# Query transposes and index products placed between the channel units of a hybrid block's projection, with smaller edits to the first projection and to the expert loop

## The chip, the cores and the metric

The kernel runs on one core of a Trainium2 chip. The metric is the device time of one execution in microseconds (us). TensorE is written PE in the profile, VectorE DVE, ScalarE ACT, GpSimd POOL and SyncE SP.

## The reference

One decoder layer on 512 tokens of width 1024, all in float32:

```python
xn = rms_norm(h, norm1_g)
b_gate, c_gate, xt, q, k, v, qi, ki, wi, ga, gb = split(xn @ w_in)
y_a = b_gate * causal_conv3(c_gate * xt)                    # 8 channel groups
q, k = partial_rope(rms_norm(q)), partial_rope(rms_norm(k)) # 8 heads, 2 kv heads
qi, ki = partial_rope(qi), partial_rope(ki)                 # 8 index heads of 64
# for each block of 128 queries:
iscore = sum_h wi[h] * relu(qi[h] @ ki.T * IDX_SCALE)       # causal
sel = top_k(iscore, 128)                                    # 128 of up to 512 keys
y_b = softmax attention over the selected keys
h = h + (sigmoid(ga) * y_a + sigmoid(gb) * y_b) @ w_o
hn = rms_norm(h, norm2_g)
# PEER: for each token and each of 8 heads, 16 of 128 x 128 experts:
eidx, g = two-level top-16 of hn @ peer_wq against two sets of 128 keys
h = h + sum_{head,k} g * gelu(hn . peer_u[eidx]) * peer_v[eidx]
```

The first block of 128 queries sees 128 keys at most and selects 128, so for it the causal mask alone decides; its index scores are not used.

## The kernel before, in words

Each engine has its own program, written out by hand in the order in which it runs; semaphores join them. Nothing is scheduled by a planner. The work falls into three stages.

**Token projections.** `w_in` comes in units of 512 KB through four slots of SBUF. SP fetches a unit as soon as TensorE has finished with the slot (`w_used`), ScalarE rounds it to its high part (`split_weights`, L837), GpSimd (for the first four units VectorE) forms the low part (L1115, `w_ready`), and TensorE multiplies in three passes (`split_product`, L500 to L502). Four token groups of 512 columns come first (`TOK_KINDS`: index queries qi, keys and values kv, queries q0 and q1), four units each, and between qi and kv one unit for the index key (`U_KI`). In the first of them TensorE works block by block of 128 tokens (`first_projection`), since the blocks of x arrive and are normalized one after another. VectorE normalizes and rotates each group (`token_group`), TensorE transposes it (`token_turns`, L576), ScalarE copies the result out (`turns_out`, L911).

**Index scores and channel units.** After the last token group TensorE transposes q0 and then computes 24 index products, 8 heads for each of the blocks 1 to 3 (L611), with 256, 384 and 512 keys. ScalarE applies relu (L937, two buffers), VectorE multiplies by the head's weight and adds (L1270, L1273). Only then come 40 channel units of 24 matmuls each (`channel_products`, ScalarE copies out at L948): five for each of 8 channel groups, with the short convolution on VectorE (`short_conv`, L1281 to L1286). VectorE meanwhile handles q1 (`token_group`), and selects the keys of blocks 1, 2 and 3 by 16 rounds of top-8 (L1297, L1298). After unit 24 TensorE computes the first block's attention scores, after unit 32 it transposes its probabilities (which wait for VectorE at L1347), after unit 36 it multiplies by the values. The output projection of block 0, its norm and its expert queries follow.

**Expert loop.** 512 rows, 16 for each of 32 iterations (4 blocks of tokens by 8 heads). GpSimd gathers one row per token, 128 x 8 KB, into a ring of 8 slots (L1141). VectorE forms the dot product (L1519), ScalarE the gelu (L1068), the product with the router's weight (L1071) and a diagonal matrix of it (L1079), TensorE adds the second half of the row through that matrix (L804), which frees the slot. Some rows of iterations 4 and 5 (`BY_DVE`) are added by VectorE instead (L1498). Between the rows of iterations 0 to 13 the engines do side work for the blocks 1 to 3: attention (`side`), output projection (L764, 12 matmuls a unit), norm (L1378), the expert queries (`side_query`, L778) and key scores (`side_keyscore`, L787). VectorE handles each pair of rows as a group, which `gelu_groups` says; the next iteration's routing (L1433 to L1477) stands between the pairs.

## Time and profile before

| | |
|---|---|
| median of 3 runs | 1769.39 us (1766.31 to 1770.75) |
| profiled execution, device time | 1767.12 us |
| its span, first to last instruction | 1765.2 us |
| PE, DVE, ACT, POOL busy | 86%, 67%, 37%, 44% of the span |
| mean granted TensorE clock | 0.972 |
| HBM read | 599.65 MB, 341 GB/s over the span |

The profile shows each engine's instructions with their start, their duration and what ended the idle time before them. A matmul's stated duration runs longer than its distance to the next, since matmuls are pipelined: for the three-pass matmuls 0.39 us stated, 0.23 us apart. Where the text speaks of the cost of matmuls it goes by distances.

### The profile page before, as it was taken

What the parts mean: (1) busy time and instruction counts of PE and PEld (TensorE: products, weight loads), DVE (VectorE), ACT (ScalarE), POOL (GpSimd) and SP (SyncE); (2) the same over time, 40 slices, a digit from 0 to 9 for tenths busy, and PEclk for the clock granted to TensorE, in tenths of its full rate; (3) what the DMA queues carried; (4) which work ended last, traced back from release to release, by engine and by line L of the source; (5) the groups of instructions that cost most, each with busy time, mean ns of one, the idle gap of its engine ahead of it and who ended that gap; (6) DMA issues with size and microseconds to landing.
All of it is one profiled execution on the core that took longest, in us unless ns stands there. A gap on an engine that the chain in (4) does not pass through costs nothing.

```text
span 1765.2 us, 18239 instructions
## 1 busy us (share of the span) xinstructions
PE 1518.1 (86%) x4604; PEld 816.1 (46%) x4604; DVE 1179.1 (67%) x2818; ACT 647.8 (37%) x1794; POOL 769.5 (44%) x572
## 2 busy tenths in 40 slices
PE   7989999989899996899999987777777777778776
PEld 6867888857455443444444442333332323333332
DVE  4369973326788777566666766666677777666666
ACT  4344333313688323333333333333333333333333
POOL 1432444403444433344443444555555545545552
PEclk9999999999999998999999999999999999999999
DMA  4221222278999999989999999999999999999998
GB/s 164 84 72 60 95 95 91 88 296 324 421 411 397 418 411 365 399 342 420 419 419 417 387 415 421 422 421 416 418 423 422 421 421 418 418 392 422 422 422 366
DMA packets 94152, 602.59 MB, mean 341 GB/s; under 512 B 10369, under 2 KB 12801, under 8 KB 28545
## 3 DMA queue, kind: packets, MB, share of 16 engines
q0 software_dynamic: 73728, 536.90, 73.9%
q1 hardware_dynamic: 20352, 64.88, 10.4%
q8 instruction: 27, 0.44, 0.1%
q14 instruction: 45, 0.36, 0.1%
HBM read 599.65 MB, written 2.10 MB: 341 GB/s over the span
## 4 chain that ended last, share of the span: by engine, by line
PE 19%; DMA 17%; DVE 12%; issue 9%; POOL 2%; ACT 2%; DVEq 0%; POOLq 0%; ACTq 0%
DMA arena<-in_uv,eidx 17%; PE banks L804 14%; DVE arena L1519 4%; PE banks L778 4%; POOL arena L1141 2%; ACT ireg L1079 1%; DVE topi L1436 1%; DVE ireg L1437 1%; DVE topi L1443 1%; DVE kiT L1473 1%; DVE ireg L1466 0%; DVE ireg L1470 0%; DVE kiT L1433 0%; DVE kiT L1440 0%; PE banks L787 0%
## 5 line engine op out<-in xcount | busy, mean ns | idle before, releaser
L804 PE MATMUL banks<-arena,ireg 128*128 128x512 f32 x2000 | 946.8, 622 | 217.0 <-ACT ireg L1079 214.8
L1141 POOL DMA_INDIRECT arena<-in_uv,eidx x512 | 638.8, 1248 | 754.0 <-PE banks L804 544.3
L804 PEld LDWEIGHTS banks<-arena,ireg 128*128 128x128 f32 x2000 | 379.1, 197 | 761.0 <-issue 409.6
L1519 DVE CUSTOM_DVE_ANT_0 arena<-arena,tokmaj 128x1024 f32<-128x1024 f32 x384 | 463.9, 1225 | 269.9 <-DMA arena<-in_uv,eidx 266.6
L1068 ACT ACTIVATE kiT<-kiT 128x2 f32<-128x2 f32 (+1 forms) x258 | 52.4, 203 | 766.6 <-DVE kiT L1519 766.3
L1115 POOL TENSOR_TENSOR w_lo<-arena,w_hi 128x1024 fp32r<-128x1024 f32 x53 | 129.1, 2436 | 221.0 <-ACT w_hi L837 221.0
L1519 DVE CUSTOM_DVE_ANT_0 arena<-arena,xn 128x1024 f32<-128x1024 f32 x128 | 154.0, 1224 | 70.3 <-DMA arena<-in_uv,eidx 69.9
L1079 ACT ACTIVATE ireg<-cst,kiT 128x128 f32<-128x128 f32 x500 | 171.7, 387 | 11.0 <-PE banks L804 10.3
L500 PE MATMUL banks<-x_hi,w_hi 128*128 128x512 f32 x328 | 128.7, 392 | 0.0
L502 PE MATMUL banks<-x_hi,w_lo 128*128 128x512 f32 x328 | 127.7, 389 | 0.0
L501 PE MATMUL banks<-xn_lo,w_hi 128*128 128x512 f32 x328 | 127.6, 389 | 0.0
L1071 ACT ACTIVATE kiT<-kiT 128x1 f32<-128x1 f32 x512 | 123.1, 287 | 8.6 <-ACT kiT L1068 0.2
L837 ACT ACTIVATE w_hi<-arena 128x1024 fp32r<-128x1024 f32 x57 | 60.4, 1061 | 152.9 <-DMA arena<-in_w_units 152.9
L778 PE MATMUL banks<-arena 128*128 128x384 f32 x256 | 85.0, 486 | 0.0
L501 PEld LDWEIGHTS banks<-xn_lo,w_hi 128*128 128x128 f32 x328 | 61.6, 188 | 13.2 <-issue 0.5
L500 PEld LDWEIGHTS banks<-x_hi,w_hi 128*128 128x128 f32 x328 | 61.6, 188 | 13.2 <-issue 0.5
L502 PEld LDWEIGHTS banks<-x_hi,w_lo 128*128 128x128 f32 x328 | 61.6, 188 | 12.7
L778 PEld LDWEIGHTS banks<-arena 128*128 128x128 f32 x256 | 48.1, 190 | 34.0 <-issue 4.1
L1068 ACT ACT_TABLE_LOAD x43 | 55.2, 1283 | 0.8
L500 PE MATMUL banks<-w_hi,x_hi 128*128 128x512 f32 x128 | 51.5, 402 | 3.0 <-DVE xn_lo L1185 2.9
L502 PE MATMUL banks<-w_hi,xn_lo 128*128 128x512 f32 x128 | 50.6, 395 | 0.0
L501 PE MATMUL banks<-w_lo,x_hi 128*128 128x512 f32 x128 | 50.5, 395 | 0.0
(175 smaller groups left out, 1289.7 us busy)
## 6 DMA issues: line engine op xcount, KB each, us to landing
arena<-in_w_units SPq DMA_DIRECT2D x105, 512.0 KB, 3.4
arena<-in_uv,eidx POOLq DMA_INDIRECT x512, 11.8
tokmaj<-in_x SPq DMA_DIRECT2D x4, 512.0 KB, 7.0
arena<-in_x SPq DMA_DIRECT2D x1, 1536.0 KB, 11.4
out_h<-arena SPq DMA_DIRECT2D x1, 1536.0 KB, 5.3
vreg<-in_keys_t SPq DMA_DIRECT2D x8, 128.0 KB, 12.2
arena<-in_rows SPq DMA_DIRECT2D x1, 512.0 KB, 9.6
arena<-in_x SPq DMA_DIRECT2D x1, 512.0 KB, 5.3
```

Of the source, the lines that this page charges most:

```text
L500: pe.matmul(out, w[0], x[0], start=first, stop=False)
L501: pe.matmul(out, w[0], x[1], start=False, stop=False)
L502: return pe.matmul(out, w[1], x[0], start=False, stop=last)
L778: ins = pe.matmul(banks[:, a, 0:SB], w[:, k, :], hn_full[:, k, P:], start=(k == 0), stop=(k == KC - 1))
L804: ins = pe.matmul(banks[:, 4 + 2 * (blk % 2) + s, :], diag[:, n % DIAGS, :], slots[:, slot(k), D + s * 512:D + (s + 1) * 512], start=(head ...
L837: act.activation(hi, full, ACT.Copy).then_inc(w_split, 1)
L1068: act.activation(gel[:, ks[0]:ks[-1] + 1], dots[:, ks[0]:ks[-1] + 1], ACT.Gelu).then_inc(gel_done, 1)
L1071: act.activation(wts[:, k:k + 1], gel[:, k:k + 1], ACT.Copy, scale=gprob[:, i % 2, k:k + 1]).then_inc(wts_done, 1)
L1079: act.activation(diag[:, n % DIAGS, :], ident, ACT.Copy, scale=wts[:, k:k + 1]).then_inc(diag_done, 1)
L1115: pool.tensor_tensor(lo, full, hi.bitcast(F32), ALU.subtract).then_inc(w_ready, 1)
L1141: pool.indirect_dma_start(slots[:, slot(k), :], None, uv, bass.IndirectOffsetOnAxis(eidx[:, i % 2, k:k + 1], 0)).then_inc(row_in[slot(k)], 16)
L1519: dve.tensor_tensor_reduce(out=slots[:, slot(k), 0:D], in0=slots[:, slot(k), 0:D], in1=token, scale=1.0, scalar=0.0, op0=ALU.mult, op1=ALU ...
```

## The change

- The index queries of block 0 are no longer computed, transposed or rotated. The blocks are taken in the order 1, 2, 3, 0 (`FIRST_ORDER`), and the first projection covers three blocks; `U_KI`, which needs all four, waits for block 0.
- The four transposes of q0 and of q1 and the 24 index products are no longer three stretches of their own. One transpose follows each of the channel units 1 to 4 (q0) and 16 to 19 (q1); two index products follow each of the units 3 to 6 (block 1), 11 to 14 (block 2) and 20 to 23 (block 3). The 24 units stand written out, without a loop. The first of them now waits for the last copy of the q1 projection.
- VectorE's order follows: its part of q1 ahead of all index sums, and the selection for block 3 behind the first block's score maxima and ahead of its probabilities.
- ScalarE takes the square root for the q0 norm ahead of a weight unit instead of behind it.
- In the expert loop every row is a group of its own (`gelu_groups`). Rows 1, 6 and 12 of iteration 5 go back from VectorE to TensorE, while rows 4, 9 and 14 stay (`BY_DVE`). Two of the three gain products of the second norm move a quarter of an iteration back. In iteration 6 the two first `side_query` calls stand a quarter apart instead of together, each with its key score a quarter behind it.

```diff
+FIRST_ORDER = tuple(range(1, NT)) + (0,)
+WOVEN = 24
+Q0_TURN, Q1_TURN = 1, 16
+INDEX_FROM = (None, 3, 11, 20)
-BY_DVE = ((), (), (), (), (1, 4, 6, 9, 12, 14), (1, 4, 6, 9, 12, 14))
+BY_DVE = ((), (), (), (), (1, 4, 6, 9, 12, 14), (4, 9, 14))
...
+        def index_pair(n):
+            for b in range(1, NT):
+                if INDEX_FROM[b] <= n < INDEX_FROM[b] + IH // 2:
+                    h = 2 * (n - INDEX_FROM[b])
+                    return [(b, h), (b, h + 1)]
+            return []
         def gelu_groups(i, j):
-            return [[2 * j], [2 * j + 1]] if i == ITERS - 1 and j >= 6 else [[2 * j, 2 * j + 1]]
+            return [[2 * j], [2 * j + 1]]
...
+                first_product(3, 1)
                 turn_first(3)
-                first_product(3, 1)
                 for q in range(4):
-                    for b in range(2, NT):
-                        first_product(q, b)
+                    first_product(q, 2)
...
-            pe.wait_ge(tp_out, NT * len(TOK_KINDS))
-            channel_products(0, 20)
-            token_turns("q1")
-            channel_products(20, 4)
+            pe.wait_ge(tp_out, NT * len(TOK_KINDS) - 1)
+            for n in range(WOVEN):
+                channel_product(0, n)
+                if 0 <= n - Q0_TURN < 4:
+                    token_turn("q0", n - Q0_TURN)
+                if 0 <= n - Q1_TURN < 4:
+                    token_turn("q1", n - Q1_TURN)
+                for b, h in index_pair(n):
+                    index_product(b, h)
...
                         if i == I_QUERY:
                             for a in range(2):
-                                if q == 2:
+                                if q == 2 + a:
+                                    side_keyscore(r, 0, a)
+                                if q == 1 + a:
                                     side_query(r, 0, a)
-                                if q == 3:
-                                    side_keyscore(r, 0, a)
...
-                    for b in range(1, NT):
+                    gained(resid[:, 1, :], 0, g2row, xn_tok[:, 1, :])
+                if g == G_TURN:
+                    for b in range(2, NT):
                         gained(resid[:, b, :], b - 1, g2row, xn_tok[:, b, :])
```

On TensorE, before, the index products stand in one run behind the transposes of q0 (L576, x3 the last three of four), each waiting for the relu of the last but one:

```order
L576 MATMUL banks<-cst,arena 128x128 [waits tt_out]
L576 MATMUL banks<-cst,arena 128x128 x3
L611 MATMUL banks<-kiT,ireg 128x256 [waits pad_set,part_out,tt_out]
L611 MATMUL banks<-arena,ireg 128x256
L611 MATMUL banks<-kiT,ireg 128x256 [waits id_relu]
L611 MATMUL banks<-arena,ireg 128x256 [waits id_relu]
```

And now, on ScalarE, around the channel units 3 to 6 (L976 copies a unit out, L935 a transpose of q0, L947 is the relu, L859 the rounding of a later weight unit):

```order
L976 ACTIVATE arena<-banks 128x512 [waits w_used]
L935 ACTIVATE arena<-banks 128x512 [waits tt_done]
L947 ACTIVATE arena<-banks 128x256 [waits id_done] x2
L859 ACTIVATE w_hi<-arena 128x1024 [waits w_in0]
L976 ACTIVATE tokmaj<-banks 128x512 [waits w_used]
L935 ACTIVATE arena<-banks 128x512 [waits tt_done]
L947 ACTIVATE arena<-banks 128x256 [waits id_used,id_done] x2
L859 ACTIVATE w_hi<-arena 128x1024 [waits w_in1]
L976 ACTIVATE arena<-banks 128x512 [waits cv_done,w_used]
L947 ACTIVATE arena<-banks 128x256 [waits id_used,id_done] x2
```

A relu that waits for VectorE (`id_used`) now stands ahead of the rounding of a weight unit and of the next copy-out; before, all relus stood ahead of the first channel unit.

On VectorE the stretch from the index sums of block 3 (L1307 to L1312) on now reads as follows; L1318 to L1323 are a short convolution, L1381 to L1384 the first block's maxima, and the 16 rounds of selection for block 3 stand behind the last row shown and ahead of the probabilities. Before, all three index sums stood ahead of q1, and all three selections ahead of `short_conv(1)`:

```order
L1307 TENSOR_SCALAR maskreg<-arena,wi 128x512 [waits id_relu,cv_done]
L1310 SCALAR_TENSOR_TENSOR maskreg<-arena,wi,maskreg 128x512 [waits id_used,id_relu] x7
L1312 TENSOR_TENSOR maskreg<-maskreg,cst 128x128 [waits id_used]
L1318 TENSOR_TENSOR arena<-arena 128x512 [waits cp_out,ch_dve]
L1319 TENSOR_SCALAR arena<-arena,par 128x512 [waits ch_dve]
L1321 SCALAR_TENSOR_TENSOR arena<-arena,par 128x512 [waits ch_dve] x2
L1322 TENSOR_TENSOR arena<-arena 128x512 [waits ch_dve]
L1323 TENSOR_TENSOR arena<-arena 128x512 [waits ch_dve]
L1381 TENSOR_TENSOR arena<-banks,cst 128x512 [waits s_done,cv_done]
L1383 TENSOR_REDUCE st<-arena 128x4 [waits ch_dve]
L1384 TENSOR_TENSOR arena<-arena,st 128x512 [waits ch_dve]
```

In iteration 6 of the expert loop, on TensorE, before (behind row 11; L778 are the two queries, L804 the rows, two matmuls each):

```order
L804 MATMUL banks<-arena,ireg 128x512
L778 MATMUL banks<-arena 128x384 [waits q_out,st_in2,hn_out]
L778 MATMUL banks<-arena 128x384 x7
L778 MATMUL banks<-arena 128x384 [waits q_out,st_in3]
L778 MATMUL banks<-arena 128x384 x7
L804 MATMUL banks<-arena,ireg 128x512 [waits diag_done]
```

and now, at the same place (L800 is the second query, L809 the key score of the first; the first query stands four rows ahead of this):

```order
L826 MATMUL banks<-arena,ireg 128x512
L809 MATMUL banks<-vreg,kreg 128x128 [waits k_out,q_out,key2_in0]
L809 MATMUL banks<-vreg,kreg 128x128 x2
L800 MATMUL banks<-arena 128x384 [waits q_out,st_in3]
L800 MATMUL banks<-arena 128x384 x7
L826 MATMUL banks<-arena,ireg 128x512 [waits diag_done]
```

## Rows read from the trace of the kernel before

**Rows 1.** The page: what the DMA engines moved in 40 equal slices of the span.

```profile
GB/s 164 84 72 60 95 95 91 88 296 324 421 411 397 418 411 365 399 342 420 419 419 417 387 415 421 422 421 416 418 423 422 421 421 418 418 392 422 422 422 366
```

**Rows 2.** Busy time by stretch: PE, PEld, DVE, ACT, POOL, then PEclk, DMA share, GB/s.

```profile
520.00:560.00 40.00, 39.93 (x153) 22.18 (x152) 33.89 (x99) 31.70 (x77) 17.54 (x15) 1.00 0.99 396
...
640.00:680.00 40.00, 34.54 (x78) 14.85 (x76) 29.51 (x58) 13.18 (x36) 13.66 (x12) 0.92 0.98 389
680.00:720.00 40.00, 29.83 (x78) 13.41 (x78) 32.78 (x79) 18.68 (x53) 15.50 (x14) 0.86 0.95 382
720.00:760.00 40.00, 35.72 (x98) 18.38 (x97) 25.07 (x66) 12.03 (x38) 11.26 (x11) 0.91 0.92 355
760.00:800.00 40.00, 37.82 (x105) 18.66 (x104) 24.55 (x64) 12.63 (x38) 17.05 (x16) 1.00 0.94 375
...
1120.00:1160.00 40.00, 31.23 (x66) 12.21 (x65) 28.91 (x72) 13.41 (x45) 20.20 (x16) 0.96 1.01 422
```

**Rows 3.** Timeline of PE, q0's transposes and the index products: start, duration, instruction.

```profile
120.60 3.53 PE L576 MATMUL banks<-cst,arena 128*128 128x128 f32 x16 [3.08 <-DVE arena L1222]
123.93 0.79 PE L611 MATMUL banks<-kiT,ireg 128*128 128x256 f32 x2
...
128.82 0.70 PE L611 MATMUL banks<-kiT,ireg 128*128 128x256 f32 x2 [1.65 <-ACT arena L937]
...
144.65 0.39 PE L501 MATMUL banks<-xn_lo,w_hi 128*128 128x512 f32 x1
```

**Rows 4.** Timeline of PE, q1's transposes between channel units.

```profile
253.27 1.03 PE L576 MATMUL banks<-cst,arena 128*128 128x128 f32 x8
...
255.51 0.48 PE L500 MATMUL banks<-x_hi,w_hi 128*128 128x512 f32 x1
```

**Rows 5.** Timelines of SP, POOL and PE around the fifth weight unit.

```profile
33.06 5.76 SPq L390 DMA_DIRECT2D arena<-in_w_units  x3
...
37.44 2.40 POOL L1115 TENSOR_TENSOR w_lo<-arena,w_hi 128x1024 fp32r<-128x1024 f32 x1 [35.20 <-ACT w_hi L837]
...
27.38 1.09 PE L494 MATMUL banks<-cst,tokmaj 128*128 128x128 f32 x8 [0.24 <-DVE tokmaj L1164]
...
40.87 0.39 PE L500 MATMUL banks<-x_hi,w_hi 128*128 128x512 f32 x1
```

**Rows 6.** Timeline of ACT, the copy-out of the q1 projection.

```profile
116.54 2.06 ACT L900 ACTIVATE arena<-banks 128x512 f32<-128x512 f32 x4
```

**Rows 7.** Timeline of DVE: q1, the three selections, a convolution.

```profile
146.37 2.29 DVE L1241 TENSOR_TENSOR arena<-arena 128x2048 f32<-128x2048 f32 x1
...
164.09 0.42 DVE L1297 MAX8 mx<-maskreg 128x8 f32<-128x256 f32 x1
...
180.18 0.56 DVE L1297 MAX8 mx<-maskreg 128x8 f32<-128x384 f32 x1
...
207.21 0.69 DVE L1297 MAX8 mx<-maskreg 128x8 f32<-128x512 f32 x1
...
233.51 0.69 DVE L1281 TENSOR_TENSOR arena<-arena 128x512 f32<-128x512 f32 x1
...
239.96 0.69 DVE L1281 TENSOR_TENSOR arena<-arena 128x512 f32<-128x512 f32 x1
```

**Rows 8.** Timelines of DVE and PE in the expert iterations 6 and 7.

```profile
737.94 1.23 DVE L1427 COPY arena<-banks 128x384 f32<-128x384 f32 x2 [9.21 <-PE banks L787]
...
712.91 7.13 PE L804 MATMUL banks<-arena,ireg 128*128 128x512 f32 x16 [0.40 <-ACT ireg L1079]
...
746.28 6.70 PE L804 MATMUL banks<-arena,ireg 128*128 128x512 f32 x8 [4.28 <-ACT ireg L1079]
```

**Rows 9.** Timeline of ACT, two pairs of rows behind each other.

```profile
533.61 0.20 ACT L1068 ACTIVATE kiT<-kiT 128x2 f32<-128x2 f32 x1
...
534.82 0.19 ACT L1068 ACTIVATE kiT<-kiT 128x2 f32<-128x2 f32 x1
```

**Rows 10.** Timeline of POOL, the first gather.

```profile
408.42 1.09 POOL L1141 DMA_INDIRECT arena<-in_uv,eidx  x1 [56.06 <-issue]
```

More of the change, by code:

```diff
@@ L893, in copy_out @@
                         act.wait_ge(tt_done, TURN0[TOK_KINDS[g - 2]] + TURNS[TOK_KINDS[g - 2]])
-                    if g == 0 and b == 0:
+                    if g == 0 and b == 1:
                         act.wait_ge(n_sq, NT)
@@ L1287, in short_conv, with keep_best @@
                 dve.wait_ge(cv_done, 4 + m + 1)
-            for b in range(1, NT):
-                if b == NT - 1:
-                    dve.wait_ge(tt_done, TURN0["q1"])
-                    link.then(dve.memset(u_pad[:, :, 0:CONV_K - 1], 0.0))
-                    short_conv(0)
+            def keep_best(b):
                 for _ in range(TOPK_KEYS // 8):
@@ L1299, in _ @@
                 link.then(dve.tensor_scalar(masks[b], masks[b], TAKEN / 2, MASKED, ALU.is_gt, ALU.mult))
+            index_sum(1)
+            dve.wait_ge(tt_done, TURN0["q1"])
+            link.then(dve.memset(u_pad[:, :, 0:CONV_K - 1], 0.0))
+            short_conv(0)
+            keep_best(1)
+            short_conv(1)
+            index_sum(2)
+            keep_best(2)
+            short_conv(2)
+            index_sum(3)
+            short_conv(3)
             def att_max(n, probs, free):
@@ L1333, in heads_of @@
                 return ap[:, 4 * t:4 * t + 4, 0:P]
-            for m in range(1, 5):
-                short_conv(m)
             for t in range(2):
```

187 lines of the change are left out of this document (101 added, 86 removed).

## The prediction

> **What bounds the kernel now.** I read the page first, for what the transfers do over the whole span [rows 1]. Each slice is 44 us. In the first eight slices the DMA engines move under 165 GB/s; from the tenth on they move mostly 410 to 423. So there are two kernels in one. In the second, a row of the gather is 128 x 8 KB = 1.05 MB, 2.5 us at 422 GB/s, and 512 of them are 1272 us that nothing in this change shortens. The slices at 365, 399 and 342 are the exception. Next I read busy time by stretch [rows 2]: from 640 to 800 us the engines moved 389, 382, 355 and 375 GB/s. Against the 422 of a settled stretch that is 3.1 + 3.8 + 6.4 + 4.5 = 17.8 us of transfer time lost, and 2.5 us more in 520 to 560. These losses are the only part of the loop that edits of it can win back.
>
> The first stage is bounded by TensorE. Its timeline is an unbroken row of matmuls 0.23 us apart, with one large hole in it [rows 3]: the last projection matmul ends at 117.5, the transposes of q0 start at 120.60 (3.08 us idle, VectorE is late with q0), and the channel units run at their pace from 144.65 - 0.23 = 144.4 on. That is 26.9 us for 16 transposes and 24 index products. In the loop's troubled stretch I read the chain of waits, and then both timelines [rows 8]: TensorE idles 4.28 us before 746.28, because VectorE idled 9.21 us before 737.94 for TensorE's key score.
>
> **The change, part by part.** All sums are against the profiled execution, 1767.12 us.
>
> *Index products and q0's transposes in between.* The transposes cost 255.51 - 253.27 = 2.24 us where TensorE runs them without a hole [rows 4]. (After the 3.08 us hole the same 16 took from 120.60 to 123.93, 3.33 us: TensorE comes back from such a hole at half pace for a while.) The index products 5 to 24 took from 128.82 to 144.4, 15.6 us; the first four took 4.9 us with two waits in them, and have the shape of the next four, which take 0.59 us each [rows 3]: 2.4 us. So 2.24 + 15.6 + 2.4 = 20.2 us of TensorE's time stay, and 26.9 - 20.2 = 6.7 us go. This holds if no woven product waits. It waits for the relu of the product two before, which is the last pair's, 5.5 us ago; the relu waits for VectorE. VectorE's work up to there: q1 (146.4 to 164.1 before, some 18 us [rows 7]), begun at about 117, ends near 135 and the first pair comes after unit 3, near 140. Then it has 5.5 us per pair and needs 1.0 to 1.6 us. Block 1's selection (164.1 to 180.2, 16 us) and two convolutions (6.5 us each, 233.51 to 239.96) lie between the pairs of units 6 (near 162) and 11 (190); ready near 192, needed by the second pair at 197. Block 2's (180.2 to 200.7, 20.5 us) ends near 233, the next pair comes near 248. So the cover is 5 us at the tightest place, and I cost the waits at nothing. Gone, each late microsecond there stalls ScalarE's queue (the relu stands ahead of the rounding of a weight unit), but that unit is needed three units, 16 us, later.
>
> *The first channel unit's new wait.* It now needs all copies of the q1 projection. ScalarE ends them at 118.60 [rows 6], TensorE would be free at 117.5: +1.2 us with the semaphore. Before, the transposes lay over it.
>
> *Block 0's index queries.* 24 matmuls of 0.227 us, 5.4 us, leave TensorE. But the index key's unit behind them must be there. Its chain: TensorE frees the slot, SP issues at 33.06, GpSimd's low part starts at 37.44 and takes 2.40, ready at 39.84: 6.8 us [rows 5]. Now the slot is freed after 6 + 6 matmuls and 8 transposes from 27.15 on (the end of the run before the turn at 27.38): 27.15 + 1.4 + 0.9 + 1.4 = 30.9. Ready at 31.1 + 6.8 = 37.9 instead of a start at 40.87: 3.0 us are won, the rest becomes a hole of 3 us from 34.9 on. The hole of 3.08 us cost 3.33 - 2.24 = 1.1 us behind it, so this one is taken at the same. The smaller transposes and copies of qi: 0.2 us. Net -2.1.
>
> *Square root ahead of a unit.* It wins VectorE 5 us on q0, whose lateness no longer bounds anything: nothing beyond the hole already counted.
>
> *Late selection for block 3.* 207.21 to 233.5, 26.3 us [rows 7], now starts behind the first maxima. By the sums above unit 23 and its pair end near 270, the convolution 278, the maxima (two times three operations of 0.7) 282, the selection 308.5, the probabilities 312 to 313; TensorE wants them after unit 31, near 316. Cover 3 to 5 us, cost nothing; gone, TensorE waits one for one, and the values' matmuls behind it.
>
> So the stage before the loop should end 6.7 - 1.2 + 2.1 = 7.6 us earlier, and everything in the loop starts that much earlier.
>
> *The loop.* Where transfers are the bound (all of it from about 1064) an earlier freed slot buys nothing. Where TensorE is the bound, what counts is its work. Three rows given back cost it 3 x 1.75 us (four rows in 7.13 [rows 8]), two of them in the stretch where it has no hole; in return the slot of row 12 comes free some 4 us sooner, since VectorE adds a row only behind the next pair. From 684 VectorE carries the chain (gain products, dot products, routing); its sum is unchanged. Then TensorE: behind the row at 719.9 come two queries, four rows and the key scores, 18 us until VectorE goes on at 737.94. Split, the first query comes before four rows instead of behind them, but TensorE has no hole there in either order, so the last key score ends at the same time. Behind it, single rows start the next matmul one dot product (1.2 us) sooner; the hole of 4.28 us shrinks to about 3, and the eight matmuls behind it, 6.70 us at half pace against 3.6, lose part of the 3.1 us extra. I take -3 for the loop, with ends of +6 (the three rows, and the wait at ScalarE below in part) and -15 (most of the 17.8).
>
> Sum: 1767.1 - 7.6 - 3 = 1756.5. The median of the runs shown stands 2.3 us above the profiled one, so the forecast for a median is 1758.5.
>
> **The rivals.**
>
> *B, the loop recovers.* Spread queries and single rows free the slots evenly, and 640 to 800 fills up. For it: the holes of 4 to 8 us that TensorE has there all wait for a pair of rows. Against: in 720 to 760 it is 35.7 of 40 busy and the work is the same. Worth up to 15: 1767.1 - 7.6 - 15 + 2.3 = 1747.
>
> *C, slower: ScalarE in iterations 0 to 3.* A pair takes 534.82 - 533.61 = 1.21 us [rows 9]. As two singles, the gelu (0.20) and the hop behind it come twice and nothing of one row lies over the other's wait: 0.2 to 0.55 more per pair. In 520 to 560 ScalarE is 31.7 of 40 busy and TensorE 39.9 [rows 2]; its eight pairs per 40 us make that up to 36.1. If the rows' chain through ScalarE is what TensorE waits for there, the extra stands on the path in each of 32 pairs: up to 17.6 us, 1767.1 - 7.6 + 17.6 + 2.3 = 1779. It decides from 0.25 us per pair on (8 us). Against: while TensorE is full the diagonals are made ahead. The Trainium skill, "ScalarE: Activation LUTs", section "What ACT_TABLE_LOAD costs", has an ACTIVATE at 186 ns plus 0.833 ns per element of a lane, so that a gelu of one column costs what one of two costs. By it the 254 added gelus would take 47 us of ScalarE over the loop.
>
> *D, no change: a cover breaks.* The index sums or block 3's selection come late and TensorE waits in the woven units or after unit 31. Each sum of VectorE above has 3 to 5 us of cover; 8 us late in one place gives 3 to 5 us of wait, and with a loop at 0: 1767.1 - 3.5 + 2.3 = 1766. The same time comes out if the transfers of the loop swallow the earlier start, which nothing in the slices suggests.
>
> **How the numbers follow.** Forecast 0.57 (1753 to 1763 by itself), B 0.20, C 0.09, D 0.14. A change below 0.3%, 5.3 us, can hardly be told from none. Faster: the forecast, B and a little of D, 0.79. Same: most of D, 0.12. Slower: C, 0.09. The range leaves out C and the far end of B: 1746 to 1768.
>
> **What would show it.** The first gather issued 7 to 8 us earlier than 408.42 [rows 10]; the index key's product at about 38 with a hole of 3 us before it; 24 units with transposes and products in them in about 153 us and no wait of TensorE for a relu; the probabilities of the first block ready before unit 31 ends; in the loop, 355 GB/s at the place of 720 to 760 nearly as it is, and no stretch before 600 below 396. The prediction is wrong if TensorE waits for VectorE in the woven units, if block 3's selection ends behind unit 31, or if the loop is longer or more than 8 us shorter than before.

## The result: 1749.6 us, a gain nearly twice the forecast's

The changed kernel takes **1749.64 us** (median of 4 runs, 1748.25 to 1753.26), the kernel before, run beside it, 1767.85 us (1764.52 to 1770.75). The ratio is 0.989, with a 95% interval of 0.9873 to 0.9906: 18 us, or 1.1%, where 1758.5 us had been forecast, a gain of 0.6%. The sign is right, and the time lies in the range, which reached from hardly any gain to one of 23 us. The size is wrong. Both halves gave more than their terms: the stage ahead of the loop 10 to 13 us where 7.6 had been forecast, the expert loop about 7 to 9 where it had been 3.

The page of the changed kernel, what the DMA engines moved in 40 slices of the span:

```profile
span 1746.5 us, 18305 instructions
GB/s 165 97 85 85 84 85 84 97 313 365 421 414 388 418 414 400 367 384 420 417 420 417 410 415 421 422 421 422 421 422 421 421 422 421 412 399 422 422 421 347
```

Two things differ from [rows 1]. The loop starts sooner (313 and 365 where 296 and 324 stood), and two dips are shallower: the slice that had 342 now has 384, and the slice of 387 far behind it now has 410. The same by stretches of the changed kernel (busy time of PE, PEld, DVE, ACT, POOL, then PEclk, DMA share, GB/s):

```profile
520.00:560.00 40.00, 38.74 (x150) 21.58 (x149) 32.94 (x96) 34.36 (x84) 17.30 (x15) 1.00 0.97 385
...
640.00:680.00 40.00, 32.57 (x70) 13.74 (x69) 26.20 (x59) 16.29 (x44) 16.39 (x15) 0.93 0.97 394
680.00:720.00 40.00, 36.77 (x113) 18.73 (x112) 26.82 (x56) 19.75 (x59) 15.21 (x13) 0.99 0.93 367
720.00:760.00 40.00, 36.91 (x100) 18.23 (x99) 25.09 (x67) 15.65 (x47) 14.20 (x14) 0.96 0.95 376
760.00:800.00 40.00, 39.60 (x110) 19.65 (x109) 28.46 (x70) 16.71 (x49) 19.74 (x17) 1.00 1.01 420
...
960.00:1000.00 40.00, 39.18 (x108) 19.31 (x107) 28.67 (x73) 18.41 (x55) 18.72 (x16) 1.00 1.00 410
```

Beside [rows 2], 760 to 800 went from 375 to 420 GB/s, while 520 to 560 fell from 396 to 385 with ScalarE at 34.36 us busy instead of 31.70.

**The first stage.** TensorE's timeline of the changed kernel (start, duration, instruction, in brackets the idle time before it and what ended it), with the places that the prediction named:

```profile
36.85 0.50 PE L512 MATMUL banks<-x_hi,w_hi 128*128 128x512 f32 x1 [2.81 <-POOL w_lo L1149]
37.19 0.40 PE L513 MATMUL banks<-xn_lo,w_hi 128*128 128x512 f32 x1
37.42 0.39 PE L514 MATMUL banks<-x_hi,w_lo 128*128 128x512 f32 x1
...
114.96 0.50 PE L512 MATMUL banks<-x_hi,w_hi 128*128 128x512 f32 x1 [1.26 <-ACT arena L924]
...
126.02 0.60 PE L588 MATMUL banks<-cst,arena 128*128 128x128 f32 x4
126.38 0.48 PE L512 MATMUL banks<-x_hi,w_hi 128*128 128x512 f32 x1
...
137.87 0.60 PE L588 MATMUL banks<-cst,arena 128*128 128x128 f32 x4
138.31 0.60 PE L626 MATMUL banks<-kiT,ireg 128*128 128x256 f32 x2
138.74 0.59 PE L626 MATMUL banks<-arena,ireg 128*128 128x256 f32 x2
138.98 0.58 PE L512 MATMUL banks<-x_hi,w_hi 128*128 128x512 f32 x1
```

and POOL's, the first gather:

```profile
395.37 1.09 POOL L1175 DMA_INDIRECT arena<-in_uv,eidx  x1 [54.85 <-issue]
```

The index key's product starts at 36.85 instead of 40.87 [rows 5], 4.0 us earlier, with a hole of 2.81 us before it. The new wait of the first channel unit is 1.26 us. The woven turns and products run with no wait: 126.38 - 126.02 = 0.36 us for a turn (four matmul records), 1.1 us for a turn and two products. The first matmul behind them takes a longer step than the usual 0.23 us: 0.32 behind a turn, 0.42 behind products with 256 keys. From the first channel unit (114.96) to the first block's scores (265.47) the 24 units with all that is woven in take 150.5 us, where about 153 had been forecast. The first gather is issued at 395.37 instead of 408.42 [rows 10], 13.1 us earlier, where 7 to 8 had been forecast.

**The loop.** TensorE's waits over the whole span (total, times, longest), first of the changed kernel, then of the kernel before:

```profile
PE banks L826 <- ACT ireg L1113: 191.0, 191, 4.0
```

```profile
PE banks L804 <- ACT ireg L1079: 214.8, 152, 7.6
```

More waits, but shorter ones. At the key scores in iteration 7 of the changed kernel, DVE and then PE:

```profile
724.38 0.56 DVE L1473 COPY arena<-banks 128x384 f32<-128x384 f32 x1 [6.29 <-PE banks L809]
```

```profile
724.18 3.60 PE L826 MATMUL banks<-arena,ireg 128*128 128x512 f32 x8
730.87 0.70 PE L826 MATMUL banks<-arena,ireg 128*128 128x512 f32 x1 [3.09 <-ACT ireg L1113]
```

VectorE's wait for the key score is 6.29 us instead of 9.21, TensorE's behind it 3.09 instead of 4.28 [rows 8]. That is the hole that the forecast saw shrink to about 3, nearly to the number. It is only a small part of what the loop gained: at the last gather the changed kernel is 20.0 us ahead, 6.9 more than at the first. By the first gather of each iteration it is 13.1 us ahead at the start of the loop, only 9.1 at iteration 7, 16.7 at iteration 8 and 21.8 at iteration 16, and from there on it stays at 19.4 to 21.9.

### The profile page after: what moved, and what is told of

It reads as the page before. It is cut to its first block, busy times and chain, and to the rows that moved or that the text cites. A ratio compares the mean times of both kernels' runs of the same rounds, so it can differ in the third digit from the quotient of the medians.

```text
span 1746.5 us, 18305 instructions
## 1 busy us (share of the span) xinstructions
PE 1523.7 (87%) x4588; PEld 808.0 (46%) x4588; DVE 1169.3 (67%) x2815; ACT 770.4 (44%) x2050; POOL 781.3 (45%) x572
## 4 chain that ended last, share of the span: by engine, by line
PE 22%; DMA 19%; DVE 15%; issue 9%; ACT 2%; POOL 1%; DVEq 0%; POOLq 0%; ACTq 0%
DMA arena<-in_uv,eidx 19%; PE banks L826 15%; DVE arena L1565 5%; PE banks L800 4%; PE banks L786 2%; POOL arena L1175 1%; DVE ireg L1483 1%; DVE topi L1482 1%; DVE topi L1489 1%; ACT ireg L1113 1%; DVE kiT L1519 1%; DVE ireg L1512 1%; DVE ireg L1516 1%; DVE kiT L1486 1%; DVE kiT L1479 1%
## 5 line engine op out<-in xcount | busy, mean ns | idle before, releaser
L826 PE MATMUL banks<-arena,ireg 128*128 128x512 f32 x2012 | 962.4, 624 | 194.7 <-ACT ireg L1113 191.0
L1175 POOL DMA_INDIRECT arena<-in_uv,eidx x512 | 651.0, 1271 | 733.6 <-PE banks L826 503.6
L1102 ACT ACTIVATE kiT<-kiT 128x1 f32<-128x1 f32 x512 | 102.9, 201 | 597.4 <-DVE kiT L1565 595.9
L1113 ACT ACTIVATE ireg<-cst,kiT 128x128 f32<-128x128 f32 x503 | 202.0, 402 | 34.3 <-PE banks L826 15.4
L1105 ACT ACTIVATE kiT<-kiT 128x1 f32<-128x1 f32 x512 | 150.8, 295 | 16.7
L512 PE MATMUL banks<-x_hi,w_hi 128*128 128x512 f32 x328 | 132.4, 404 | 4.1 <-POOL w_lo L1149 2.8
L859 ACT ACTIVATE w_hi<-arena 128x1024 fp32r<-128x1024 f32 x57 | 60.4, 1061 | 137.0 <-DMA arena<-in_w_units 136.9
L800 PE MATMUL banks<-arena 128*128 128x384 f32 x256 | 85.3, 486 | 0.4 <-ACT arena L1039 0.4
L800 PEld LDWEIGHTS banks<-arena 128*128 128x128 f32 x256 | 47.9, 190 | 34.5 <-issue 3.6
L512 PE MATMUL banks<-w_hi,x_hi 128*128 128x512 f32 x120 | 47.9, 399 | 3.1 <-DVE xn_lo L1219 2.5
## 6 DMA issues: line engine op xcount, KB each, us to landing
arena<-in_uv,eidx POOLq DMA_INDIRECT x512, 12.7
```

What stands on the lines that cost most here:

```text
L512: pe.matmul(out, w[0], x[0], start=first, stop=False)
L800: ins = pe.matmul(banks[:, a, 0:SB], w[:, k, :], hn_full[:, k, P:], start=(k == 0), stop=(k == KC - 1))
L826: ins = pe.matmul(banks[:, 4 + 2 * (blk % 2) + s, :], diag[:, n % DIAGS, :], slots[:, slot(k), D + s * 512:D + (s + 1) * 512], start=(head ...
L859: act.activation(hi, full, ACT.Copy).then_inc(w_split, 1)
L1102: act.activation(gel[:, ks[0]:ks[-1] + 1], dots[:, ks[0]:ks[-1] + 1], ACT.Gelu).then_inc(gel_done, 1)
L1105: act.activation(wts[:, k:k + 1], gel[:, k:k + 1], ACT.Copy, scale=gprob[:, i % 2, k:k + 1]).then_inc(wts_done, 1)
```

## The experiments

Each ratio is to the kernel before on the same chip. Where two variants are compared, the difference is of their ratios or medians, and a single interval is about 2.5 us wide to each side, so that of a difference of two is about 3.5.

| run | median us | ratio | 95% interval |
|---|---|---|---|
| stage only | 1758.52 | 0.9941 | 0.9925 to 0.9957 |
| loop only | 1761.94 | 0.9962 | 0.9948 to 0.9976 |
| unwoven | 1755.54 | 0.9925 | 0.9909 to 0.9941 |
| pairs | 1759.54 | 0.9940 | 0.9922 to 0.9959 |
| single rows on the kernel before | 1760.79 | 0.9968 | 0.9957 to 0.9980 |
| a wait per bank | 1749.49 | 0.9899 | 0.9884 to 0.9913 |
| block 0's queries back | 1752.83 | 0.9918 | 0.9905 to 0.9930 |
| single rows to iteration 7 | 1753.41 | 0.9929 | 0.9915 to 0.9942 |
| the changed kernel again | 1750.88 | 0.9898 | 0.9883 to 0.9913 |
| single rows from iteration 8 | 1758.05 | 0.9935 | 0.9922 to 0.9949 |
| six rows | 1750.66 | 0.9896 | 0.9881 to 0.9912 |
| queries together | 1751.75 | 0.9907 | 0.9893 to 0.9920 |
| hole filled | 1750.09 | 0.9903 | 0.9886 to 0.9920 |
| gains together | 1751.44 | 0.9911 | 0.9896 to 0.9925 |

**Stage or loop.** The changed kernel with the loop of before (its BY_DVE rows, pairs, first queries and gain products put back), and the kernel before with the loop's edits alone:

```diff
-BY_DVE = ((), (), (), (), (1, 4, 6, 9, 12, 14), (4, 9, 14))
+BY_DVE = ((), (), (), (), (1, 4, 6, 9, 12, 14), (1, 4, 6, 9, 12, 14))
...
-            return [[2 * j], [2 * j + 1]]
+            return [[2 * j], [2 * j + 1]] if i == ITERS - 1 and j >= 6 else [[2 * j, 2 * j + 1]]
...
```

The two other pieces are shown further down, where each is taken back alone. "Loop only" is the kernel before with all of them the other way round.

> The changed kernel with the expert loop of before: pairs of rows, six rows of iteration 5 on VectorE, gain products and first queries together. Theory 1 (the stage ahead of the loop gives 12.8 us, as the first gather's issue says, 395.4 against 408.4, and the loop gives 6 more by itself): 12 to 14 us under the kernel before, the first gather at 395 to 396, and every later iteration ahead of before by the same 13 us. Rival 1 (the loop's 6 us come because it starts at another time against the weight stream): about 18 us under before with no edit of the loop.

> The kernel before with all edits of the expert loop and nothing else. Theory 1: 4 to 8 us under before, the first gather at 408, the gain made between the starts of iterations 7 and 14. Rival 1: no gain. The forecast's own figure for this was 3 us.

Measured -0.59% (10.4 us) and -0.38% (6.7 us), 17 us together against 18 for both at once: the halves add up. The stage alone stayed under the 12 to 14 us expected. Its profile says where: its first gather is issued at 398.83, 9.6 us ahead of before and not 13.1, and 2.5 of the missing 3.5 us are lost because TensorE ran slowly for longer behind the hole ahead of the index key (below). Nine profiles have the stage as the change has it, and their first gathers are 9.6 to 13.1 us ahead, 11.2 in the middle one. The two profiles of the changed kernel are the two best of them. In its loop the variant wins nothing more, it is 9.6 us ahead at the last gather too.

**Woven or in one run.** All transposes of q0 and all 24 index products stand ahead of the first channel unit again, and their sums ahead of q1. The transposes of q1 stay woven, and ScalarE's square root for the q0 norm stays ahead of the weight unit:

```diff
+            token_turns("q0")
+            for b in range(1, NT):
+                for h in range(IH):
+                    index_product(b, h)
...
             for n in range(WOVEN):
                 channel_product(0, n)
-                if 0 <= n - Q0_TURN < 4:
-                    token_turn("q0", n - Q0_TURN)
...
-                for b, h in index_pair(n):
-                    index_product(b, h)
```

> The changed kernel with q0's transposes and the 24 index products in one run ahead of the first channel unit again, and VectorE's index sums ahead of q1. What it keeps is block 0's dropped index queries, the block order and the loop. Theory 1: the woven form gives 9.4 us of the stage's 12.8 (TensorE from the end of the q1 projection to the scores 160.0 against 150.6), so this is about 9 us slower than the changed kernel: 10 us under before. The forecast had 6.7 less 1.2 for it, that is 5.5: by that it would be 14 us under before.

1755.54 us, 5 to 6 above the changed kernel (1749.64 and 1750.88), and not the 9 of theory 1. The number fits the forecast's 6.7 - 1.2 = 5.5 us for the weaving, but it does not confirm it, since this variant is not the stage of before. VectorE waits 5.28 us for the root of q0 in the kernel before, and 0.28 us here (first before, then this run):

```profile
105.84 0.25 DVE L1156 RECIPROCAL st<-st 128x16 f32<-128x16 f32 x1 [5.28 <-ACT st L855]
```

```profile
101.35 0.25 DVE L1189 RECIPROCAL st<-st 128x16 f32<-128x16 f32 x1 [0.28 <-ACT st L878]
```

So q0 is ready in time, and the 3.08 us hole ahead of its transposes is gone without any weaving. From the start of the last matmul of the q1 projection to the first block's scores TensorE takes 160.3 us before, 156.1 in this run and 152.2 in the changed kernel: 4.2 us go without the weaving and 4.0 by it. That the earlier root takes the 4.2 is argued from these two rows; no run moves the root alone. This profile's first gather (404.34) is 9.0 us behind that of the changed kernel, but 2.0 of them stand ahead of the index key's product (38.84 against 36.85) and 2.3 in the slow pace behind it, neither of which is the weaving.

**Pairs again.** The dots stand for the counts of two waits, which follow the number of gelus:

```diff
-            return [[2 * j], [2 * j + 1]]
+            return [[2 * j], [2 * j + 1]] if i == ITERS - 1 and j >= 6 else [[2 * j, 2 * j + 1]]
...
```

> The changed kernel with rows in pairs again at ScalarE and VectorE. Theory 1 (single rows are what the loop gains by, since TensorE's holes of 4 us and more with half pace behind them vanish: longest wait of TensorE for a diagonal 4.0 us against 7.6): 5 to 7 us slower than the changed kernel, 12 to 14 under before. Rival 2 (the spread queries give it): within 2 us of the changed kernel, some 17 to 19 under before.

1759.54 us: 9 us are lost by the medians, 7.4 by the ratios (0.9940 and 0.9898), more than the 5 to 7 expected, and the kernel stands where "stage only" stands. Single rows carry the loop's gain. The same edit alone, on the kernel before:

> The kernel before with its rows one by one and nothing else of the change. Theory 1 (single rows alone carry the loop's gain, the three other edits of the loop are worth about nothing): as much as all loop edits together gained on before, 6 to 9 us, ratio 0.995 to 0.9965; rows of iteration 8 on start 3 to 8 us earlier than before. Theory 2 (the three rows given back to TensorE and the spread queries are needed for it, because they cut the holes of 640 to 800 us): at most 2 us, ratio 0.999 to 1.000. Theory 3 (the singles cost ScalarE time in iterations 0 to 3): iteration 4 starts 5 us or more later than before.

-0.32% (5.7 us), within the interval of "loop only". The other three edits of the loop add nothing that can be seen, and the next three runs take them back one by one.

**The three other edits of the loop, taken back singly.**

```diff
-BY_DVE = ((), (), (), (), (1, 4, 6, 9, 12, 14), (4, 9, 14))
+BY_DVE = ((), (), (), (), (1, 4, 6, 9, 12, 14), (1, 4, 6, 9, 12, 14))
```

> The changed kernel with the six rows of iteration 5 again on VectorE, three of them given back by the change. Theory 1 (in single rows it doesn't matter who adds these three, since TensorE and VectorE wait for one another there): within 1.5 us of the changed kernel. Theory 2 (the forecast's account: each costs TensorE 1.75 us and it has no hole): 2 to 5 us faster than the changed kernel. Theory 3 (VectorE's rows hold up the chain to the key scores): 2 us or more slower.

1750.66 us, no difference. VectorE's six rows did bring 640 to 680 to 411 GB/s from 394, but iteration 8 was only 1.5 us ahead of the changed kernel and iteration 15 was 2 us behind it.

```diff
-                                if q == 2 + a:
-                                    side_keyscore(r, 0, a)
-                                if q == 1 + a:
+                                if q == 2:
                                     side_query(r, 0, a)
+                                if q == 3:
+                                    side_keyscore(r, 0, a)
...
```

> The changed kernel with the two first queries of the later blocks in one place again, in the third quarter of iteration 6, and both key scores in the last. Theory 1 (TensorE has no hole there in either order, the last key score ends at the same time): within 1.5 us of the changed kernel. Theory 2 (spread queries are what brings the transfers back): 3 to 8 us slower, with 355 to 365 GB/s in 700 to 760 instead of 367 and 376.

1751.75 us, 0.9 above the changed kernel on the same chip. The dip moved (397 and 348 GB/s in 680 to 760 instead of 367 and 376) and kept its size: the mean of the two stretches is the same within 1 GB/s. In both the last key score ends 65.0 us behind the first gather of iteration 6 (at 725.45 and 724.34).

```diff
-                    gained(resid[:, 1, :], 0, g2row, xn_tok[:, 1, :])
-                if g == G_TURN:
-                    for b in range(2, NT):
+                    for b in range(1, NT):
                         gained(resid[:, b, :], b - 1, g2row, xn_tok[:, b, :])
...
```

> The changed kernel with the three gain products of VectorE in one step of iteration 4 again, where the change does one there and two in the next step. Theory 1 (VectorE's sum is the same, and nothing else of the loop's gain hangs on it than the single rows): within 1.5 us of the changed kernel, ratio 0.989 to 0.991. Theory 2 (3.7 us of gain products in one piece hold up dot products and so slots at 671 us): 2 to 4 us slower, and 640 to 680 under 394 GB/s.

1751.44 us. The ratio of 0.9911 lies just outside the 0.989 to 0.991 of theory 1, but 2.3 us from the changed kernel's 0.9898 is less than the interval: no difference that can be told.

**Where single rows pay.** In one run only iterations 0 to 7 take their rows singly, in the other only those from 8 on. A gelu of a pair raises its count by two, so that every wait keeps its meaning. The first of the two runs (the second has i >= PH):

```diff
-            return [[2 * j], [2 * j + 1]]
+            if i < PH or (i == ITERS - 1 and j >= 6):
+                return [[2 * j], [2 * j + 1]]
+            return [[2 * j, 2 * j + 1]]
...
```

> The changed kernel, with single rows in iterations 0 to 7 and pairs of rows from iteration 8 on. Theory 1 (single rows pay where the stage's work is woven into the loop, up to about 800 us, and from there the transfers set the pace whatever the rows do): the whole gain of the single rows stays, 1750, ratio 0.989. Theory 2 (they pay in the settled stretch too, where a slot comes free sooner and a transfer starts sooner): half of the 9 to 10 us is lost, 1754 to 1755, ratio 0.992, and the distance to the changed kernel grows from iteration 8 to the end.

> The changed kernel, with pairs of rows in iterations 0 to 7 and single rows from iteration 8 on, the mirror of the run with single rows in 0 to 7 (which was 3.9 us over the changed kernel's time). Theory 1 (the two halves' gains add up; the late half's is in 800 to 1064 us, where the part of the work left for the loop is still woven in, and above all in 960 to 1000, where pairs moved 383 to 395 GB/s and single rows 410 to 414): 5 to 6 us over the changed kernel, ratio 0.9925; 408 GB/s or more in 960 to 1000, and iterations 16 to 31 at one distance from the changed kernel. Theory 2 (one early gain that the late singles only keep): nearly all 10 us lost, ratio 0.995.

Neither half keeps all of it: without the late ones 4 us are lost by the medians (5 by the ratios), without the early ones 7, which is more than the 5 to 6 expected. The first theory for the early run, that from 800 us on the transfers hide it, fell. Of the second run's first theory one sign did not come: 960 to 1000 us moved 389 GB/s where 408 or more had been expected. Four kernels by two stretches of the loop (columns as above): pairs throughout, single rows up to iteration 7, single rows from iteration 8, and the changed kernel:

```profile
640.00:800.00 160.00, 141.97 (x375) 68.35 (x374) 104.43 (x248) 55.38 (x166) 61.82 (x56) 0.96 0.96 375
800.00:1060.00 260.00, 240.41 (x630) 114.96 (x629) 175.13 (x436) 87.39 (x286) 106.99 (x98) 0.98 1.00 410
```

```profile
640.00:800.00 160.00, 142.06 (x386) 68.56 (x385) 107.72 (x253) 65.50 (x195) 64.33 (x56) 0.99 0.98 394
800.00:1060.00 260.00, 236.49 (x626) 112.52 (x625) 174.80 (x436) 87.05 (x288) 113.50 (x101) 0.99 1.01 413
```

```profile
640.00:800.00 160.00, 143.57 (x380) 69.52 (x379) 105.45 (x251) 60.02 (x176) 62.63 (x56) 0.95 0.96 378
800.00:1060.00 260.00, 243.64 (x634) 116.13 (x633) 175.18 (x438) 112.34 (x338) 110.69 (x100) 0.97 1.01 414
```

```profile
640.00:800.00 160.00, 145.85 (x389) 70.35 (x388) 106.58 (x250) 68.40 (x199) 65.53 (x57) 0.97 0.97 389
800.00:1060.00 260.00, 242.03 (x629) 114.16 (x628) 176.17 (x440) 113.00 (x341) 121.40 (x102) 0.98 1.01 417
```

Pairs against the changed kernel: (389 - 375) / 422 x 160 = 5.3 us of transfer time in the first stretch, (417 - 410) / 422 x 260 = 4.3 us in the second, 9.6 us in all. At the last gather these two profiles are 12.7 us apart, 2.1 of them there already at the first gather, so the loop makes 10.6. With single rows from iteration 8 on the first stretch stays low (378) and the second gets part of its rate (414). With single rows up to iteration 7 the first stretch has its rate (394), and the second moves 413, more than with pairs throughout.

A rate in a fixed window also depends on which piece of the loop falls into it. The first gathers of the iterations do not. Those of iterations 8 and 16, first with pairs, then in the changed kernel:

```profile
762.67 0.94 POOL L1175 DMA_INDIRECT arena<-in_uv,eidx  x1 [6.60 <-issue]
1096.98 1.95 POOL L1175 DMA_INDIRECT arena<-in_uv,eidx  x1 [0.54 <-issue]
```

```profile
756.60 0.93 POOL L1175 DMA_INDIRECT arena<-in_uv,eidx  x1 [6.60 <-issue]
1083.55 1.38 POOL L1175 DMA_INDIRECT arena<-in_uv,eidx  x1 [0.77 <-issue]
```

Iterations 8 to 15 take 334.3 us in pairs and 327.0 in the changed kernel, 332.0 in the kernel before. Over all profiles the two kinds part cleanly. In iterations 8 to 15 the twelve kernels with single rows there won 1.1 to 5.1 us on the kernel before, and the three variants with pairs there lost 0.8 to 2.3. In iterations 0 to 7 the twelve with single rows won 3.1 to 6.6, and the three with pairs between -0.3 and 2.0. From iteration 16 on no kernel wins anything more. Both halves pay, and about equally.

What a single row does shows where nothing else is in the way. TensorE's timeline near 1085 us, with pairs and then in the changed kernel:

```profile
1084.44 3.70 PE L826 MATMUL banks<-arena,ireg 128*128 128x512 f32 x8 [1.42 <-ACT ireg L1113]
1090.37 3.70 PE L826 MATMUL banks<-arena,ireg 128*128 128x512 f32 x8 [2.22 <-ACT ireg L1113]
```

```profile
1085.18 1.98 PE L826 MATMUL banks<-arena,ireg 128*128 128x512 f32 x4 [0.51 <-ACT ireg L1113]
1087.66 1.98 PE L826 MATMUL banks<-arena,ireg 128*128 128x512 f32 x4 [0.50 <-ACT ireg L1113]
```

One row every 2.48 us, its slot free at once, against two rows in a block behind 1.4 to 2.2 us of idle time. There the transfers set the pace and it wins nothing. That in 640 to 1060 us it wins by giving a slot back to the gather sooner is the reading that fits; no run separates it from the shorter waits of TensorE.

**Block 0's index queries.** Their 24 matmuls are done again, behind those of block 3, and nobody reads them:

```diff
                 for q in range(4):
                     first_product(q, 2)
+                    first_product(q, 3)
...
```

> The changed kernel with the index queries of block 0 computed again, 24 matmuls behind those of block 3, and not used: their copies and turns stay out. Theory 1 (all 5.4 us of these matmuls came off the path in the profiled execution, less the hole that stays): the index key's product starts at about 40 instead of 36.85, without a hole, and the kernel is 3 to 4 us slower than the changed one, 1753; ratio 0.991. Theory 2 (TensorE comes out of the hole at half its clock in most executions, so that little of it is won, as one to two us of the forecast's 2.1): 1750 to 1751.5, ratio 0.990. With the hole filled the granted clock is 1.00 from 40 us on.

1752.83 us: 3.3 above the variant with a wait per bank on the same chip (1749.49), and 3.5 above the changed kernel by the ratios (0.9918 and 0.9898). The index key's product starts at 41.38 with no hole before it (about 40 had been expected), the granted clock is 1.00 in 33 to 40 and in 40 to 45 us, and the first gather is issued at 400.28. The forecast's 2.1 us are lower than this, but inside its interval.

**A wait per bank, and the changed kernel again.**

```diff
-            pe.wait_ge(tp_out, NT * len(TOK_KINDS) - 1)
             for n in range(WOVEN):
+                if n < NT:
+                    pe.wait_ge(tp_out, NT * (len(TOK_KINDS) - 1) + n)
```

> The changed kernel; the first four channel units each wait only for the copy that frees their own bank, where all waited for the last copy of the q1 projection. Theory 1 (the 1.26 us hole before the first channel unit is paid in full): the first unit starts about 1.2 us earlier behind the q1 projection, and so does all behind it; 1748.4 against the changed kernel's 1749.6, ratio to the kernel before 0.988. Theory 2 (the relus, sums and weights behind it are then late instead): no change, 1749.6.

> The changed kernel itself, to have it beside the variants on the same chip. It should stand at 1748 to 1751, ratio 0.989 to 0.990. If the granted clock behind the 2.8 us hole differs from execution to execution, this profile may show it under 1.00 from 33 to 45 us, and its first gather then issues at 396 to 398 instead of 395.4.

The hole of 1.26 us ahead of the first channel unit is gone, and the median is the same (1749.49). A gain of 1.2 us is below what medians can tell here. The trace does show it: from the last matmul of the q1 projection to the first block's scores TensorE takes 150.6 us instead of 152.2. But the first gather of this profile (397.36) is 2.0 us later than the changed kernel's all the same, as the index key's product starts 1.7 us later (38.57) and TensorE comes out of the hole ahead of it slowly. The run with the waits per bank:

```profile
38.57 0.80 PE L512 MATMUL banks<-x_hi,w_hi 128*128 128x512 f32 x1 [2.98 <-POOL w_lo L1150]
39.16 0.63 PE L513 MATMUL banks<-xn_lo,w_hi 128*128 128x512 f32 x1
39.59 0.63 PE L514 MATMUL banks<-x_hi,w_lo 128*128 128x512 f32 x1
```

Here the starts are 0.43 us apart for six matmuls, in the changed kernel 0.23 to 0.24 at the same place. The second profile of the changed kernel was again without the slow pace, its first gather 13.0 us ahead.

**The hole filled.** With the waits per bank, 12 matmuls on x into a free bank, read by nobody, ahead of the index key's product:

```diff
                     pe.wait_ge(x_ready, 2 * NT)
+                    for n in range(12):
+                        pe.matmul(banks[:, 7, :], x_hi[:, n % KC, 0:P], x_hi[:, n % KC, :], start=True, stop=True)
                     pe.wait_ge(w_ready, U_KI + 1)
...
```

> The changed kernel with the waits of each bank for the first four channel units, and with 12 matmuls whose results nobody reads in the hole ahead of the index key's product (both factors are x, the target is a bank that is free there). Theory 1 (TensorE's clock falls because of the hole, and a filled hole keeps it): granted clock 1.00 from 33 to 45 us, first gather 396 or earlier although the hole is no shorter, 1748 to 1749.5 where the run with the bank waits alone had 1749.5; ratio 0.9885 to 0.9895. Theory 2 (the fall of the clock has another cause, as a level that comes on its own in this stretch): 0.75 to 0.9 in one of the two windows all the same, and no gain.

```profile
34.41 2.88 PE L603 MATMUL banks<-x_hi 128*128 128x512 f32 x12
37.57 0.50 PE L512 MATMUL banks<-x_hi,w_hi 128*128 128x512 f32 x1 [0.27 <-POOL w_lo L1152]
37.91 0.40 PE L513 MATMUL banks<-xn_lo,w_hi 128*128 128x512 f32 x1
```

The pace is full from the first matmul on, the first gather is 13.5 us ahead, and the profiled execution has the shortest span of all (1744.8 us). The clock came as theory 1 said. The time did not: the median of its 6 runs, 1750.09 (1745.76 to 1753.85), and the ratio of 0.9903 lie outside what theory 1 gave (1748 to 1749.5, 0.9885 to 0.9895) and can't be told from the changed kernel. No variant beats the changed kernel measurably.

## Why the prediction was right in sign and wrong in size

**Right.** TensorE bounds the stage, and from about 1064 us on the transfers the loop. The first channel unit's wait, +1.2: 1.26 in the trace, and about 1.5 by the trace of the run with a wait per bank. Covers at nothing: no woven product or turn has a wait in brackets, and VectorE ends the first block's probabilities at 307.7, 3.1 us ahead of their transposes at 310.83, at the low end of the 3 to 5 us forecast. Spread queries end their last key score no sooner: the run with them together agrees. The hole ahead of the index key, 3 us: 2.81.

**Mis-sized: the stage, -7.6 us.** By the profile it was 13.1, by the middle one of nine profiles 11.2, by the run with the stage only 10.4, in an interval from 7.6 to 13.3, so that the forecast is at its edge. The 13.1 of the two profiles divide so. The index key's product starts 4.0 us earlier instead of 3.0: the slot of its weight unit came free at 30.1, not 31.1. To the last matmul of the q1 projection 0.2 go back. The term of +1.1 for the slow pace behind the hole was not paid in either profile of the changed kernel; the other seven with this stage paid 0.9 to 2.5, so that here the changed kernel's profiles were lucky and the term was not wrong. From there to the first block's scores 8.1 us are won, where 6.7 - 1.2 = 5.5 had been counted. From the scores to the first gather another 1.1 (131.0 and 129.9 us) had been put at nothing.

Two prices made the 5.5 too low. A turn was taken at 2.24 / 4 = 0.56 us, "without a hole", but [rows 4] leave out a row with a wait in it:

```profile
254.60 1.15 PE L576 MATMUL banks<-cst,arena 128*128 128x128 f32 x8 [0.30 <-ACT arena L911]
```

Woven, a turn takes 0.36 us and lengthens the next step by 0.09: 8 x 0.11 = 0.9 us. The index products were taken at 18.0 us for 24, as in the run of before. Woven, a pair takes 0.86, 1.29 and 1.71 us with 256, 384 and 512 keys, the longer step behind it counted, in all 4 x 3.86 = 15.4: 2.6 us less. Some 0.7 us of these 3.5 went in slightly longer steps elsewhere. The prediction also put the removal of the 3.08 us hole under the weaving alone. The unwoven run lacks that hole too, so the earlier square root, which the prediction put at nothing, would probably have removed it by itself.

**Wrong: the loop, -3 us.** It was about 7 to 9. The step that failed is the sentence "These losses are the only part of the loop that edits of it can win back", with its sum of 640 to 800 (and 2.5 us in 520 to 560). Nearly half of what single rows won lies behind 800 us, where the prediction had counted nothing: of the 10.6 us between the loop with pairs and that of the changed kernel 4.9 come between the first gathers of iterations 9 and 16 (796 to 1084 us). The page showed a dip there too, the 387 in [rows 1]: in the stretch table of the kernel before it is this row, and beside it stand five stretches of 414 to 419 under a ceiling of 422.

```profile
960.00:1000.00 40.00, 38.10 (x102) 18.74 (x101) 27.05 (x63) 14.10 (x46) 16.02 (x14) 0.96 0.95 383
```

The queries and key scores of the later blocks are still woven in there. The changed kernel moved 410 in that stretch, (410 - 383) / 422 x 40 = 2.6 us. But this one stretch doesn't tell the kinds apart: with pairs it moved 383 to 406 GB/s in four profiles, with single rows 387 to 414 in twelve. The longer one does so a little: 410 to 413 with pairs and 412 to 417 with single rows in 800 to 1060, and the iterations' first gathers above do it more clearly. The second fault lies in the size given to single rows in 640 to 800: they were priced at one hole, which shrank as foreseen, and their share in every pair of rows was left out. The prediction looked for what an edit does at the worst place, and this edit acts at all of them up to iteration 16. The three rows given back, which the forecast feared at 3 x 1.75 us, cost nothing that can be seen (the run with six rows).

**The rivals.** B, the loop recovers, gave 1747 and came nearer than the forecast. Its mechanism was half right: single rows fill the loop, spread queries don't, and nearly half of the gain lies behind 800 us, where it wasn't looking. Its 15 us in 640 to 800 did not come; that its total came so near is in part luck, as the stage gave more than the 7.6 us in it. D, a broken cover, did not happen. C, ScalarE as the bound of iterations 0 to 3, was real in kind. ScalarE's timeline of the changed kernel, single rows back to back:

```profile
521.89 0.20 ACT L1102 ACTIVATE kiT<-kiT 128x1 f32<-128x1 f32 x1
522.13 0.29 ACT L1105 ACTIVATE kiT<-kiT 128x1 f32<-128x1 f32 x1
522.46 0.40 ACT L1113 ACTIVATE ireg<-cst,kiT 128x128 f32<-128x128 f32 x1
522.76 0.19 ACT L1102 ACTIVATE kiT<-kiT 128x1 f32<-128x1 f32 x1
```

0.87 us a row, so 1.74 instead of 1.21 for two [rows 9], the 0.5 us at the high end of its bounds. But the path did not grow by it as much: from the first gather to that of iteration 4 the changed kernel's lead fell from 13.1 to 11.6 us, 1.5 us and not 17.6, and the three variants with pairs there lost 0.7 to 0.9 as well. TensorE waited for a diagonal 11 times in 420 to 560 us, 11.4 us in all. The 385 GB/s of 520 to 560, under the 396 that the forecast had named as its floor there, fit this rival: single rows moved 383 to 393 in twelve profiles, pairs 391 to 398 in four. Over the loop gelu took 102.9 us for 512 operations of 201 ns, where 258 of 203 ns had taken 52.4 us: 50.5 us more. By the Trainium skill, "ScalarE: Activation LUTs", section "What ACT_TABLE_LOAD costs", it would be 47 us, an estimate from its figures; the trace agrees within 4 us. ScalarE, which is not the bound, did more work, and the kernel became faster.

**What stays open.** Why the same instructions of the stage leave the hole ahead of the index key at full pace once and at a lower one another time. The changed kernel's two profiles show 1.00; nine variants with a hole of nearly the same length (2.82 to 2.98 us) show 0.51 to 0.92 in at least one of two windows, in one profile each, so that it is open whether the program or the single execution decides. All five profiles without the hole, or with it filled, show 1.00. Open too is how much the earlier square root alone is worth, and why single rows are worth 5.7 us on the kernel before and 7 to 9 on the changed one; the intervals allow one value.

## What to carry to other kernels

When an edit changes the grain of a chain that runs all through a loop (two rows at a time or one), price it over every stretch where the bound engine falls short of its ceiling, the shallow dips too: 7 GB/s over 260 us (4.3 us) were worth nearly as much as 14 over 160 (5.3 us). Sort the page's slices by their distance to the ceiling before writing "only", and compare two kernels by the start of each iteration, since a dip moves between fixed windows. Moving a piece of work within a full stretch moves the dip and not the sum. And when a variant is to show what one part of a change is worth, look whether another part, kept in it, removes the same wait.

## What the hardware showed that was not expected

The pace behind a hole is not given by the hole's length alone. Granted clock in 33 to 40 and 40 to 45 us, with the hole ahead of the index key: changed kernel 1.00 and 1.00 (2.81 us), again 1.00 and 1.00 (2.82), gains together 0.85 and 0.87 (2.82), a wait per bank 0.88 and 0.82 (2.98), stage only 0.75 and 0.67 (2.95), unwoven 0.86 and 0.51 (2.88), hole filled 1.00 and 1.00 (0.27). The levels behind it are the two of 1.2 and 2.4 GHz, mixed in a window. In the run with a wait per bank six matmuls at 0.43 instead of 0.23 us, with the first one's longer step, are 1.5 us; the execution is charged that. From the index key's product to the last matmul of the q1 projection TensorE takes 76.0 to 76.5 us in the seven profiles at full pace, and 77.3 to 79.0 in the nine others. So one profile of a kernel with such a hole says little of the others to 1 to 3 us.
